# Attention outputs with the values as standing operand, two heads to a product; picks in three pieces; merge gates by tanh

**Profile.** One profiled execution on the slowest core, in us unless ns is written; L12 is line 12 of the kernel. 1 busy time (PEld: TensorE's weight loads), 2 busy tenths in 40 slices (PEclk: granted clock), 3 DMA queues, 4 the chain that ended last, 5 costly groups with the idle time before them and its releaser, 6 DMA issues.

```text
span 1977.3 us, 19098 instructions
## 1 busy us (share of the span) xinstructions
PE 1679.0 (85%) x6064; PEld 1020.3 (52%) x6064; DVE 1227.0 (62%) x3103; ACT 575.7 (29%) x1263; POOL 1033.4 (52%) x1072
## 2 busy tenths in 40 slices
PE   7999989899898997878689999778777687787776
PEld 7989867676565666657334444333333233333332
DVE  1123126777878677677676665776667666776664
ACT  2264211134576303422122222322222222212221
POOL 0000005535343444336577777577777777777773
PEclk9799999889798998988899999898889989989898
DMA  9435638878676788677799999999999999999995
GB/s 383 175 137 222 220 127 328 326 289 291 223 242 206 287 336 301 232 248 238 267 420 420 420 420 420 419 419 419 419 420 419 420 420 419 418 419 419 420 420 241
DMA packets 165843, 656.89 MB, mean 332 GB/s; under 512 B 18672, under 2 KB 18928, under 8 KB 152944
## 3 DMA queue, kind: packets, MB, share of 16 engines
q0 software_dynamic: 147456, 536.94, 69.6%
q1 hardware_dynamic: 17136, 109.31, 14.3%
q10 hardware_dynamic: 1152, 9.44, 1.2%
HBM read 653.51 MB, written 2.10 MB: 332 GB/s over the span
## 4 chain that ended last, share of the span: by engine, by line
DMA 18%; DVE 12%; PE 11%; POOL 7%; issue 3%; ACT 2%; DVEq 0%; POOLq 0%; SPq 0%; ACTq 0%
DMA V<-peer_v_dram,row_no 11%; PE bank L1157 8%; DMA U<-peer_u_dram,row_no 6%; DVE U L1714 6%; POOL U L720 4%; POOL V L720 3%; PE bank L1107 3%; ACT diag L1349 0%; DMA pw<-peer_w_dram 0%; DVE hot L1683 0%; DVE hot L1685 0%; DVE sel L1687 0%; DVE hi L1659 0%; ACT L1321 0%; DVE sc_rest L1652 0%
## 5 line engine op out<-in xcount | busy, mean ns | idle before, releaser
L1157 PE MATMUL bank<-V,diag 128*128 128x512 f32 x1520 | 734.7, 640 | 178.9 <-DMA V<-peer_v_dram,row_no 178.9
L720 POOL DMA_INDIRECT U<-peer_u_dram,row_no x512 | 513.9, 1004 | 341.0 <-DVE dot L1714 215.3
L720 POOL DMA_INDIRECT V<-peer_v_dram,row_no x512 | 505.7, 988 | 288.5 <-DVE h L1734 141.1
L1157 PEld LDWEIGHTS bank<-V,diag 128*128 128x128 f32 x1520 | 303.2, 204 | 598.3 <-issue 355.8
L1714 DVE CUSTOM_DVE_ANT_0 U<-U,bank 128x1024 f32<-128x1024 f32 x384 | 445.5, 1216 | 138.3 <-DMA U<-peer_u_dram,row_no 138.2
L813 PE MATMUL bank<-hnT,W 128*128 128x128 f32 (+1 forms) x960 | 229.9, 400 | 6.2 <-DMA W<-w_panels_dram 5.4
L813 PEld LDWEIGHTS bank<-hnT,W 128*128 128x128 f32 x960 | 154.5, 203 | 70.7 <-issue 16.7
L1714 DVE CUSTOM_DVE_ANT_0 U<-U,hp 128x1024 f32<-128x1024 f32 x128 | 156.0, 1220 | 24.6 <-DMA U<-peer_u_dram,row_no 24.5
L1396 ACT ACTIVATE gel<-dot 128x4 f32<-128x4 f32 x96 | 19.6, 205 | 496.8 <-DVE dot L1714 496.8
L1734 DVE SCALAR_TENSOR_TENSOR h<-V,wgt,h 128x1024 f32<-128x1024 f32 x128 | 163.7, 1279 | 0.3
L725 POOL COPY row_no<-eidx 128x16 uint32<-128x16 uint32 x32 | 9.5, 297 | 269.4 <-DVE eidx L1690 269.2
(11 more groups left out here) (211 smaller groups left out, 1922.8 us busy)
## 6 DMA issues: line engine op xcount, KB each, us to landing
W<-w_panels_dram SPq DMA_DIRECT2D x84, 1024.0 KB, 7.1
pw<-peer_w_dram SPq DMA_DIRECT2D x8, 1152.0 KB, 8.6
pw<-peer_w_dram ACTq DMA_DIRECT2D x8, 1152.0 KB, 8.3
U<-peer_u_dram,row_no POOLq DMA_INDIRECT x512, 7.7
V<-peer_v_dram,row_no POOLq DMA_INDIRECT x512, 7.7
h<-x_dram SPq DMA_DIRECT2D x7, 512.0 KB, 8.2
gain<-gains_dram SPq DMA_DIRECT2D x7, 512.0 KB, 11.2
out_dram<-hp SPq DMA_DIRECT2D x4, 512.0 KB, 6.3
```

What stands on the lines that cost most here:

```text
L720: pool.indirect_dma_start(dst, None, table, bass.IndirectOffsetOnAxis(ap=row_no[:, slot, e:e + 1], axis=0)).then_inc(signal, 16)
L1157: mm = pe.matmul(bank[:, OUT1[i] + n, :], diag1[:, g % 2, j, :], V1[g % VG][:, j, n * 512:(n + 1) * 512], start=(k == 0 and j == 0), stop= ...
```

**Old kernel.**

| what | before |
|---|---|
| median of three runs | 1978.48 us |
| profiled execution | 1979.15 us, span 1977.3 us |
| TensorE products busy, whole span | 1679.0 us (85%) |
| VectorE busy | 1227.0 us (62%) |
| ScalarE busy | 575.7 us (29%) |
| GpSimd busy | 1033.4 us (52%) |
| first part, 0 to 300 us: TensorE, VectorE, ScalarE | 276.14, 68.88, 93.16 us |
| 500 to 650 us, which hold most of the attention of tiles 1 to 3: the same | 136.58, 119.10, 100.10 us of 150 |
| 1000 to 1950 us: DMA share, rate | 1.03, 419 GB/s |
| distance of two units of attention on tile 3 (probabilities 512 wide), between 593 and 598 us | 2.53 us |
| ScalarE in one such unit: exponential, read of its sum, copy of the turned ones | 0.72, 0.19, 0.58 us |

**Computes.**

```python
# 8 query heads of 64 in 2 groups; keys and values of a branch are shared by the 4 heads of a group
s_c = einsum(q, k_cmp) * scale; p_c = masked_softmax(s_c, mask_c); o_c = einsum(p_c, v_cmp)   # 31 blocks
p_s = masked_softmax(s_s, mask_s); o_s = einsum(p_s, vb)     # selected blocks: here all of them, causal
p_w = masked_softmax(s_w, mask_w); o_w = einsum(p_w, vwb)    # sliding window of 512, causal
o_nsa = gb[..., 0:1] * o_c + gb[..., 1:2] * o_s + gb[..., 2:3] * o_w      # gates per token and head

mg = sigmoid(merge_raw)
y = mg[:, :, 0] * (o_nsa @ w_nsa_out) + mg[:, :, 1] * (o_gmlp @ w_gmlp_out)
h = h + y @ w_mix_out
h = h + memory_cross_attention(rms_norm(h, g_xattn), ...)
# PEER, 8 heads, 16 picked experts each, for every token:
half_s, half_i = top_k(sc, 16)                    # of 128 keys, for both halves of the query
best_s, pos = top_k(all 16 x 16 sums, 16); expert = take(cand_i, pos); gate = softmax(best_s)
h = h + einsum(gate * gelu(einsum(x, peer_u[expert])), peer_v[expert])
out = rms_norm(h, g_final)
```

**Change tried.** The probabilities are multiplied by gate over sum before they are turned (ScalarE, one more pass for each unit). Units are ordered so that heads hd and hd + 2 of a group follow each other, and one product takes the turned probabilities of both as its moving operand of 256 columns, with the values standing. The outputs of a tile come out turned, and the compressed branch and both others add into one PSUM bank, which is held for the whole tile and taken from the round of the others; VectorE's additions, the token-major output and its turning go. The compressed probabilities are likewise scaled before they are turned. The merge gates are tanh(x/2), to which 1 is added in the product with the branch, and the factor 0.5 is put into the addition after the mixing. Tile 0's picks of the next head are computed in three pieces, at the end of group 3, within group 4 and at its end, where one piece stood at the end of group 4.

```diff
-PROJECT_AT, SCORES_AT, TOPK_AT = 1, 3, 4
+PROJECT_AT, SCORES_AT, TOPK_AT = 0, 2, 3
-UNITS = [(t, br, h) for t in range(NT) for br in (1, 2) for h in range(HEADS)]
+
+UNITS = [(t, br, hd) for t in range(NT) for first in (0, 1, 4, 5) for br in (1, 2) for hd in (first, first + 2)]
 PER_TILE = len(UNITS) // NT
-PT_LAG, O_LAG = 2, 4
+SCALE_LAG, PT_LAG, O_LAG = 2, 3, 5
...
-        for i, n in enumerate(n for it in part for n in results(it)):
-            b = i % banks
-            out[n] = (b, used[b], last[b])
-            used[b] += 1
-            last[b] = n
+        nxt, attends = 0, [i for i, it in enumerate(part) if it[0] == "att"]
+        for i, it in enumerate(part):
+
+            turn = banks - (attends[0] <= i <= attends[-1])
+            for n in results(it):
+                nxt %= turn
+                b = banks - 1 if n[0] == "ob" else nxt
+                nxt += n[0] != "ob"
+                out[n] = (b, used[b], last[b])
+                used[b] += 1
+                last[b] = n
...
         qT = [at("qT0", [P, 4, P], A), at("qT1", [P, 4, N1 * P], 112)]
         uT = [at("uT0", [P, 4, P], A + 2), at("uT1", [P, 4, N1 * P], 118)]
-                if i >= 2:
-                    pe.wait_ge(cpt_ready, 2 * (t0 + i - 1))
-                    dst = begin(("co", t0 + i - 2))
-                    for hd in range(HEADS):
-                        mm = pe.matmul(dst[:, hd * DK:(hd + 1) * DK],
-                                       pt[ch][0:NCMP, hd // 4, hd % 4 * P:(hd % 4 + 1) * P], vc[:, hd // 4, :],
-                                       start=True, stop=True)
-                    filled(mm, ("co", t0 + i - 2))
-                if 1 <= i <= n:
-                    pe.wait_ge(cp_ready, t0 + i)
-                    for half in range(2):
-                        dst = begin(("cpt", t0 + i - 1, half))
-                        for j in range(4):
-                            hd = 4 * half + j
-                            mm = pe.transpose(dst[0:NCMP, j * P:(j + 1) * P],
-                                              sm[ch][:, (i - 1) % 3, hd * NCMP:(hd + 1) * NCMP], ident[:])
-                        filled(mm, ("cpt", t0 + i - 1, half))
+
+            def turn_compressed(ch, t):
+                pe.wait_ge(cp_ready, t + 1)
+                for half in range(2):
+                    dst = begin(("cpt", t, half))
+                    for j in range(4):
+                        hd = 4 * half + j
+                        mm = pe.transpose(dst[0:NCMP, j * P:(j + 1) * P],
+                                          csm[ch][:, t - CHUNKS[ch][0], hd * NCMP:(hd + 1) * NCMP], ident[:])
+                    filled(mm, ("cpt", t, half))
+
+            def pair_outputs(ch, u):
+
+                t0, n = CHUNKS[ch]
+                t, br, hd = UNITS[u]
+                g, par, q = hd // 4, hd % 2, (u - PER_TILE * t0) // 2
+                if u % PER_TILE == 1:
+                    begin(("ob", t))
+                dst = bank[par * DK:(par + 1) * DK, bank_of["ob", t][0], g * 2 * P:(g + 1) * 2 * P]
+                if br == 1:
+                    pe.wait_ge(cpt_ready, 2 * (t + 1))
+                    heads = cpt[ch][0:NCMP, g, :].rearrange("p (a b n) -> p b a n", a=2, b=2)[:, par, :, :]
+                    pe.matmul(dst, vc[:, g, :], heads, start=True, stop=False)
+                pe.wait_ge(vsw_ready, t0 + n)
+                pe.wait_ge(pt_ready, u + 1)
+                for kb in range(t + 1):
+                    mm = pe.matmul(dst, vsw[:, kb, br - 1, g * DK:(g + 1) * DK], pt[ch][:, q % 2, kb, :, :],
+                                   start=False, stop=(br == 2 and kb == t))
+                if u % PER_TILE == PER_TILE - 1:
+                    filled(mm, ("ob", t))
+                else:
+                    mm.then_inc(pair_done, 1)
 
             def attend(ch, i):
                 t0, n = CHUNKS[ch]
@@ -950,20 +989,11 @@
                     w = (t + 1) * P
                     filled(pe.matmul(dst[:, 0:w], q_of(hd, t), kT[g * DK:(g + 1) * DK, 0:w], start=True, stop=True),
                            ("s", u0 + i))
-                if i >= O_LAG:
-                    u = u0 + i - O_LAG
-                    t, br, hd = UNITS[u]
-                    g = hd // 4
-                    pe.wait_ge(vsw_ready, t0 + n)
-                    pe.wait_ge(pt_ready, u + 1)
-                    dst = begin(("o", u))
-                    for kb in range(t + 1):
-                        mm = pe.matmul(dst[:, 0:DK], pt[ch][:, (u - u0) % 3, kb * P:(kb + 1) * P],
-                                       vsw[:, kb, br - 1, g * DK:(g + 1) * DK], start=(kb == 0), stop=(kb == t))
-                    filled(mm, ("o", u))
+                if i >= O_LAG and (i - O_LAG) % 2:
+                    pair_outputs(ch, u0 + i - O_LAG)
                 if PT_LAG <= i < nu + PT_LAG:
                     u = u0 + i - PT_LAG
-                    pe.wait_ge(probs_ready, u + 1)
+                    pe.wait_ge(scaled, u + 1)
                     dst = begin(("pt", u))
...
+                if SCALE_LAG <= i < nu + SCALE_LAG:
+
+                    u = u0 + i - SCALE_LAG
+                    part = pr[ch][:, (i - SCALE_LAG) % 4, 0:(UNITS[u][0] + 1) * P]
+                    act.wait_ge(coef_ready, u + 1)
+                    act.activation(part, part, ACT.Copy, scale=coef[:, u:u + 1]).then_inc(scaled, 1)
                 if PT_LAG <= i < nu + PT_LAG:
                     u = u0 + i - PT_LAG
-                    w = (UNITS[u][0] + 1) * P
-                    src = need(act, ("pt", u))
-
-                    need(act, ("o", u - 3) if i - PT_LAG >= 3 else ("co", t0 + n - 1))
-                    free(act.activation(pt[ch][:, (i - PT_LAG) % 3, 0:w], src[:, 0:w], ACT.Copy), ("pt", u))
+                    t, q = UNITS[u][0], (i - PT_LAG) // 2
+                    src = need(act, ("pt", u)).rearrange("p (k n) -> p k n", n=P)
+                    if ch and i == PT_LAG:
+                        act.wait_ge(og_ready, NT)
+                    if q >= 2:
+                        pair_used(act, UNITS[u - 4][0], q - 2)
+                    free(act.activation(pt[ch][:, q % 2, 0:t + 1, (i - PT_LAG) % 2, :], src[:, 0:t + 1, :], ACT.Copy),
+                         ("pt", u))
+                if i >= O_LAG and (i - O_LAG) % PER_TILE == PER_TILE - 1:
+
+                    t = t0 + (i - O_LAG) // PER_TILE
+                    src = need(act, ("ob", t)).rearrange("p (k n) -> p k n", k=4)
+                    free(act.activation(oT[ch][:, :, own_cols(t)], src, ACT.Copy), ("ob", t))
...
-                    free(act.activation(gate_of(ch, i, g), src[:, 0:w], ACT.Sigmoid), (f"m{g}", ch, i))
+
+                    free(act.activation(gate_of(ch, i, g), src[:, 0:w], ACT.Tanh, scale=0.5), (f"m{g}", ch, i))
-                if hd + 1 < PH and k == TOPK_AT + 1:
+                if hd + 1 < PH and k == TOPK_AT + 2:
                     soft(hd + 1)
...
+                if i >= 1:
+                    t = t0 + i - 1
+                    s8 = csm[ch][:, i - 1, :].rearrange("p (h c) -> p h c", h=HEADS)
+                    keep = ckeep[:, t, :].unsqueeze(1).broadcast_to(shape)
+                    dve.wait_ge(gates_ready, ch + 1)
                     dve.wait_ge(cexp_ready, t + 1)
-                    dve.tensor_tensor(s8, s8, keep, ALU.mult).then_inc(cp_ready, 1)
-                if i >= 2:
-                    t = t0 + i - 2
-                    s8 = sm[ch][:, (i - 2) % 3, 0:HEADS * NCMP].rearrange("p (h c) -> p h c", h=HEADS)
-                    dve.wait_ge(gates_ready, ch + 1)
-                    dve.wait_ge(cp_ready, t + 1)
+                    link.link(dve.tensor_tensor(s8, s8, keep, ALU.mult))
                     link.link(dve.tensor_reduce(cst[:, 1, :], s8, AX.X, ALU.add))
                     link.link(dve.tensor_scalar(cst[:, 2, :], cst[:, 1, :], TINY, None, ALU.max))
                     link.link(dve.reciprocal(cst[:, 3, :], cst[:, 2, :]))
                     gate_c = gates[:, t, :].rearrange("p (h b) -> p h b", b=3)[:, :, 0]
                     link.link(dve.tensor_tensor(cst[:, 2, :], cst[:, 3, :], gate_c, ALU.mult))
-                    src = need(dve, ("co", t)).rearrange("p (h d) -> p h d", h=HEADS)
-                    free(dve.tensor_tensor(otok[ch][:, i - 2, :].rearrange("p (h d) -> p h d", h=HEADS), src,
-                                           cst[:, 2, :].unsqueeze(2).broadcast_to([P, HEADS, DK]), ALU.mult), ("co", t))
-                    was_read(dve, ("co", t))
+                    dve.tensor_tensor(s8, s8, cst[:, 2, :].unsqueeze(2).broadcast_to(shape), ALU.mult)\
+                       .then_inc(cp_ready, 1)
 
             def attend(ch, i):
                 t0, n = CHUNKS[ch]
@@ -1536,20 +1574,13 @@
                     free(dve.tensor_tensor_reduce(out=sm[ch][:, i % 3, 0:w], in0=src[:, 0:w],
                                                   in1=causal[:, (3 - t) * P:(3 - t) * P + w], scale=1.0, scalar=-NEG,
```

(108 more changed lines are left out.)

41 lines of the change are left out of this document (20 added, 21 removed).

**Effect.** Slower: a run takes 1.1% more time than it did.

After the change the kernel takes 2003.08 us (median of 4 runs, 2002.16 to 2006.44), beside 1980.4 us of the kernel before (4 runs, 1977.81 to 1984.25). The ratio is 1.0109, 95% interval 1.0093 to 1.0126: 22.7 us by the medians, 21.6 us by the ratio, "22" in what follows. The profiled execution took 2006.44 us, its span is 2004.7 us.

A forecast was written before the change was run, and what follows sets the result against it. TensorE was taken to set the pace where the change acts, ahead of a DMA-bound tail; 5 us from products, 9 from picks and 2 from drains made 16 us, giving 1962 us, range 1944 to 1981.

The forecast's parts named there:

- ScalarE about breaks even: ScalarE: 64 added scalings, some 27 us, against up to 25 table loads of 1283 ns and as many reloads saved by tanh gates.
- 5 us for fewer products: Outputs L961, 51.4 us: 80 products of 256 columns remain, about 37 us; 5 us of TensorE counted, token-major turning included.
- 9 for the picks: Tile 0's picks: VectorE held 8.3 us in one piece; three pieces under 4 us, seven times, gain 1 to 2 us each.
- The rival: Attention units: probabilities via VectorE and ScalarE pace 64 units, 0.3 us each, one bank fewer stalls merges; 1992 us; slower 0.11.
- The rival's other half: Merge products: one PSUM bank fewer stalls them; part of the 1992 us case, no size of its own; slower 0.11.
- VectorE, 18 us less: VectorE loses 64 additions of 0.284 us, 18 us; not the bound, but some of TensorE's 91 us idle waits for it.
- The 2 us forecast from the compressed and token-major steps: Drains of the compressed and token-major steps: 2 us gained.
- The tail: After about 1000 us gathers fill the DMA engines at 420 GB/s; the change shortens nothing there, gains come from reaching it earlier.

**Why the prediction was wrong.**

**The main cause.** The prediction was 1962 us, 16 us faster; measured were 2003.08 us, about 22 slower (ratio 1.0109). In the changed program ScalarE scales the probabilities of a unit behind the exponential of a later one, and VectorE computes the factor behind that later unit's maximum. TensorE can turn the older unit only after both, and stands idle. With these two steps exchanged on both engines, and nothing else, the kernel took 1983.71 us, ratio 1.0016 to the kernel before instead of 1.0109. So about 18 of the 22 us are the place of the scaling in the engines' order, and not its work. In the attention of tiles 1 to 3 TensorE's waits for scaled probabilities fell from 22.7 to 13.4 us and its mean clock rose from 0.86 to 0.91; the stretch shrank from 202.8 to 184.2 us. Of these 18.6 us, 8.5 are idle time of TensorE and 10.1 busy time of the same instructions. By the ratios to the kernel before, the place of the pass costs 18 us (1.0109 to 1.0016), its presence 10 (1.0016 to 0.9967, the kernel without the pass; 8 by the medians), and all else in the change gains 6.5 us.

**The step that failed.** The prediction's sum held that "ScalarE about breaks even": it charged the added scaling pass with its duration only, and put the hand-over through VectorE and back to ScalarE, which TensorE now waits for, at nothing. The runs showed 18 us for the place of that pass in the order and 8 more for its presence. The gains set against it, 5 us for fewer products and 9 for the picks, weren't there.

**The rival named, but too weakly.** The prediction named this chain, "probabilities now go to VectorE and back to ScalarE before they are turned", as the way to slower, with 0.3 us a unit, 1992 us and a chance of 0.11. The mechanism was right. Its price came near: TensorE's added idle time and its lower clock are 16 us over the 48 units of tiles 1 to 3, 0.33 us each; but the time was 11 us over the rival's, and more than half of the 16 us is the clock, which the rival didn't name, at 1.2 instead of 2.4 GHz for 57 of 202.8 us by its mean, where the kernel before had 39 of 177.0. That 0.3 came so near is in part luck. The rival's other half, one PSUM bank fewer for the round, shows nothing: in the attention of tiles 1 to 3 TensorE is idle 23.5 us, and two waits are all of it, 22.7 us for scaled and 0.8 us for copied probabilities. The diff shows that a turning was moved by one unit only (from 2 to 3 behind the score) while two hand-overs were put between, and that the scaling stands behind a newer exponential.

**"ScalarE about breaks even."** As busy time this was even better than forecast: 575.7 us before, 548.4 after, although the 64 scalings took 35 us (at the width of 512 707 ns each) and not 27. It didn't carry the conclusion. Left out altogether, the pass gives 1975.68 us, 8 us less than with the pass put first, although ScalarE is busy only 129 of the 184 us that the attention takes there. And the tanh gates, counted as a part of that balance, were a gain of their own: with sigmoids again, in the kernel with the scaling first and tile 0's projection at its old place, the time rose from 1984.26 to 1992.43 us. An engine that is busy 27 to 30% of the whole span still delays the others where it stands in a loop of hand-overs. That tanh shares a table with the exponential is borne out: the loads ahead of gelus, exponentials and gates fell from 97 (42, 30 and 25) to 55. The Trainium skill, "ScalarE: Activation LUTs", section "Table sets: the hidden batching unit", lists tanh in the exponential's set; by it the trace agrees.

**Fewer products, "about 37 us, 15 less at most", 5 counted.** By the distance from one start to the next there was nothing to gain; no run changed the products alone. TensorE in the kernel before (PE the products, PEld the weight loads), one unit at full clock:

```profile
591.96 1.12 PE L951 MATMUL bank<-ksT,qT 64*128 64x512 f32 x2
...
593.01 0.97 PEld L961 LDWEIGHTS bank<-vsw,pt 128*128 128x128 f32 x8 [0.76 <-issue]
593.01 1.10 PE L961 MATMUL bank<-vsw,pt 128*128 128x64 f32 x8
...
593.96 0.61 PE L969 MATMUL bank<-ident,pr 128*128 128x128 f32 x4
...
594.49 1.12 PE L951 MATMUL bank<-ksT,qT 64*128 64x512 f32 x2
```

The changed kernel, in the first line mostly at the lower clock (0.62 from 635.4 to 638.5 us), then at full:

```profile
635.41 3.09 PE L972 MATMUL bank<-pt,vsw 128*64 128x256 f32 x8
...
646.87 0.64 PE L968 MATMUL bank<-cpt,vc 31*64 31x256 f32 x2
...
647.44 1.94 PE L972 MATMUL bank<-pt,vsw 128*64 128x256 f32 x8
```

Eight pieces of 64 columns take 0.95 us until the next work starts (593.01 to 593.96), 0.12 us each, for one unit. Eight pieces of 256 columns take 1.94 us, 0.24 each, for two units: 0.97 us a unit. The 51.4 us of busy time before held the modelled ends of the pieces (275 ns each where they start 0.12 us apart) and stretches at the lower clock; at full clock 320 pieces at 0.12 us are 38 us, and 160 at 0.24 are 39. The compressed branch is dearer: 0.57 us a pair of heads (646.87 to 647.44), 2.3 us a tile, where eight single heads took 1.99 us. The sum had set a busy time that overlaps against one that overlaps less. The Trainium skill warns of it, "Perfetto Trace Analysis", section "Identifying the Most-Contended Engine": matmul occupancy says little of the distance to the limit, and the weight loads' busy time says more. The trace agrees in that: before, eight weight loads of L961 take 0.97 us and the eight pieces with them 0.95. The page's reason is that pipelined instructions look smaller in the trace; here their records look larger, 275 ns at a distance of 0.12 us.

**VectorE, 18 us less.** These went (1227.0 to 1209.6 us busy) and brought nothing that can be seen: even without the scaling pass, with all of VectorE's relief, the ratio to the kernel before is 0.9967, 6.5 us, and the tanh gates were worth 8 where they were taken back. No run put the additions back alone, so their own worth isn't shown. The 2 us forecast from the compressed and token-major steps aren't seen either: some 10 us of TensorE's busy time for the compressed branch came into the attention, and what left the stretch ahead of it shows only with the picks as before (187.1 us, before the change 196.8).

**Picks in three pieces, "9 in all".** With the picks whole and at their old places the changed kernel took 2003.49 us, so the package brought nothing. The earlier projection did two things: TensorE waited 5.15 us once for weights that it came too early for, and the stretch up to the attention took 196.9 us where it takes 187.1 with the picks as before; in return the attention was 3 to 4 us shorter (202.8 us, but 206.0 with the projection alone at its old place and 207.0 with all the picks there). The pieces by themselves are worth at most some 4 us (1999.76 and 2003.49 us, intervals that overlap). The prediction took VectorE's 8.3 us in one block for a loss of TensorE's and gave no price to the earlier projection.

**The tail.** That the DMA-bound part behind 1000 us would only shift was right: from the first projection of the picks of tiles 1 to 3 to the end of the span it was 1044.9 us before (932.4 to 1977.3) and 1042.2 after (962.5 to 2004.7).

**What to carry to other kernels.**

In a software pipeline over engines that each work in order, count for every hand-over how many units of slack it has, from the position of each step in each engine's program; a cheap step for an old unit belongs ahead of the waits of the new one. Here that alone was 18 us of 2003, with the same instructions. Compare products by the distance from one start to the next at the same clock, not by busy time, before counting on fewer and larger ones.

**What the runs showed of the hardware.**

- With the same instructions in another order, 8.5 us less idle time of TensorE in the attention came with 10.1 us less busy time, at a mean clock of 0.91 instead of 0.86: here the waits cost more through the granted clock than by themselves. Behind a stop of 2.25 us that ended at 632.36 us, the clock was at 1.2 GHz from 633.6 to 637.6 us, and at 2.4 GHz from 638.0 to 653.6, with TensorE busy throughout.
- At full clock float32 pieces of 64 and of 256 columns follow each other at 0.12 and 0.24 us: four times the columns for twice the time, with 128 and 64 weight columns standing.
- ScalarE takes 707 ns to scale 128x512 within SBUF, 581 ns to copy as much from PSUM; the prediction had taken them for equal.
- Gates by tanh instead of sigmoid were worth 8 us (1984.26 and 1992.43) with ScalarE busy 28 and 30% of the span; they came with 43 fewer table loads of 1283 ns.
